# Feed-forward of a two-layer encoder in float32: 18 of 22 tile pairs by seven half-size products

## The chip, the cores and the metric

One core of one Trainium2 chip. The time is the device time of one execution in microseconds; 2875.93 us is the median of three runs of the kernel before (2875.4 to 2876.94).

## The reference

A two-layer encoder step over 544 columns (512 prompt and 32 sample tokens), 1024 features, all in float32. Each layer has two feed-forwards, a token mixer, an attention into a memory, and four layer norms. The feed-forward, which the change rewrites:

```python
def swiglu(x, w_in, w_out):
    gate, up = jnp.split(x @ w_in, 2, axis=-1)
    return (jax.nn.silu(gate) * up) @ w_out
# in trunk_layer, first and last of four blocks
x = layer_norm(ALPHA * x + 0.5 * swiglu(x, lw['w_ffn1_in'], lw['w_ffn1_out']), g[0], b[0])
```

w_in is 1024 x 5632 (22 tiles of 128 gate columns and 22 of up), w_out 2816 x 1024.

## The kernel before, in words

Activations lie with features on the partitions: a feature tile is 128 partitions by T = 544 columns, used in two halves of TH = 272. Every float32 operand is split into a high part (fp32r) and the rest, so that a product is three matmuls: high times high, low times high, high times low. `part` (L386) runs them for the tiles of a weight chunk: for each 128 x 128 block both halves with the activations' high part and both with their low part, all with the weights' high part, and then, behind a second wait, the weights' low part: 8 blocks x 2 halves x 3 = 48 matmuls a chunk.

**Weights.** All weights stream through five slots in chunks of 128 x 1024 (512 KB), in the order of PHASES. SyncE issues the transfer of chunk j when chunk j - 5 has been used (semaphores `w_used`). ScalarE copies a landed chunk WR to its high part WH, GpSimd subtracts WL = WR - WH in place (L374), TensorE uses both. Each of these queues runs strictly in the order of the program, with semaphores between them.

**Feed-forward.** `ffn_in` (TensorE L509, ScalarE L1147, VectorE L1683) makes the 22 tiles of the hidden layer, each from two chunks: gate and up. The first four chunks run as a `quad` (L427) that follows the layer norm column by column; the other 20 pairs run in a loop. ScalarE takes silu of the gate tile from PSUM, VectorE multiplies by the up tile from PSUM and splits the product into HH and HL (`gated`, L1676). `ffn_out` (L568, L1218, L1700) then makes eight output tiles one after the other, each from all 22 hidden tiles, packed into 22 chunks; VectorE adds each to the residual Y (`residual`, L1571) and keeps running sums for the norm. Only the last output row is split so that the first half of the columns goes ahead (SPLIT); the two other projections with a norm behind them, wo and co, split their last two rows.

**Layer norm** (L1185, L1581) runs half by half on VectorE and ScalarE while TensorE does the second half of the last rows and, behind `x_ready`, the next `quad`.

PSUM has eight banks, in four pairs b = 0 to 3; `bank_free[b]` counts how often a pair has been emptied, and `freed` (L302) gives the count to wait for.

Of the kernel before, what the change touches and what calls it, by code (L numbers as in the profile page):

```python
# [20 lines left out]
F32 = mybir.dt.float32  # L21
# [13 lines left out]
L = 2  # L35
# [14 lines left out]
PHASES = [("f1i", 44), ("f1o", 22), ("win", 11), ("vup", 2), ("mla", 4), ("gv", 2), ("ab", 24), ("cg", 10),  # L50
          ("memk", 8), ("memv", 8), ("wo", 8), ("cq", 8), ("co", 8), ("f2i", 44), ("f2o", 22)]
CBASE = {}
_t = 0
for _n, _c in PHASES:
# [15 lines left out]
USES = [{"f1i": 21, "f1o": 4, "win": 5, "memk": 2, "memv": 2, "wo": 3, "cq": 1, "co": 3, "f2i": 21, "f2o": 4},  # L70
        {"f1i": 21, "f1o": 3, "win": 4, "memk": 2, "memv": 2, "wo": 3, "cq": 1, "co": 2, "f2i": 21, "f2o": 3},
        {"f1i": 1, "win": 1, "cg": 4, "memk": 2, "cq": 1, "f2i": 1}, {"f1i": 1, "win": 1, "cg": 4, "memk": 2, "cq": 5, "co": 1, "f2i": 1}]
# [4 lines left out]
SPLIT = [(7,), (6, 7), (6, 7), (7,)]  # L77
# [10 lines left out]
ENDS = [("f1o", m, 22 * m + 21) for m in range(7)]  # L88
# [4 lines left out]
ENDS += [("f2o", m, 22 * m + 21) for m in range(7)]  # L93
INSIDE = [(n, m) for n, m, t in ENDS if t % 8 != 7]
ENDS = {(n, m): t for n, m, t in ENDS}

# [13 lines left out]
NAME = ("f1o", "wo", "co", "f2o")  # L110


CO_PAIR = (3, 0, 1, 0, 1, 0, 1, 0)


def build(nc, io):
    with ExitStack() as ctx:
# [44 lines left out]
        HH = place("HH", FC * T, F32R)  # L162
        HL = place("HL", FC * T, F32R)
        end = at[0]
        assert end <= nc.sbuf_top
# [96 lines left out]
        def ch(c, h):  # L262
# [8 lines left out]
        names = ("const_in small_in x_in0 x_in1 x_in2 x_in3 x_hi x_ready x_done mem_in mem_hi mem_ready mem_st "  # L271
                 "group_end h_ready y_upd y_sq q_add sums_ok sums_hi stats_ready half_mm y_last sq_last st_s st_q st_rd var rstd ln_d y_fin "
                 "hist_in caches_in gla_in pooled pool_mm pool_hi pool_lo kr_ready krp_ok krot_mm "
                 "rq_sq rq_mm rq_v rq_r ck_in latr_hi lat_ready tanh_r gq_ok z_in z_mm z_abs z_l B_ok eb_ok kdE kd_sub kd_ok "
                 "kdt_mm kdt_ok ds_mm ds_rd sb_ok lv_e lv_x lv_E lv_mm lv_sel o_mm o_ok o_sq o_ms o_v o_r o_y o_hi o_lo "
                 "v_mm v_a v_d qh_mm qh_ok q_mm k_mm qk_ok gv_mm vt_ok sc_mm mx_ok exp_ok p_ok pt_mm pt_a pt_d pv_mm pv_hi pv_lo "
                 "ta_ok pl_mm pl_rd tb_ok ml_mm ml_rd smp_mm smp_sel tc_ok m_ok mx_hi mx_lo "
# [42 lines left out]
        def qk_read(l, kind, i):  # L320

            return S["qk_ok"], l * len(QK) + QK.index((kind, i)) + 1

# [55 lines left out]
        def _(pe):  # L379
# [129 lines left out]
            def ffn_in(l, name, n, between=None):  # L509
                quad(l, name, n, XH, XL, between)  # L510
                settle(pe)
                with pe.Fori(0, 4) as q:
                    for u in range(5):
                        for e in (0, 1):
                            j = CBASE[name] + 4 + 2 * u + e
                            pe.wait_ge(bank_free[e], l * UL[e] + UBASE[e][name] + q * 5 + u + 2)
                            s = j % SLOTS
                            n_ = l * ROUNDS + j // SLOTS + 2 * q
                            pe.wait_ge(hi_ready[s], n_ + 1)
                            tiles = chunk_tiles(2 * e, XH, XL)  # L520
                            for i, outs, first, last in tiles:
                                w = WH[s][:, i * 128:(i + 1) * 128]
                                for out, xh, xl in outs:
                                    mm(out, w, xh, first, False)
                                for out, xh, xl in outs:
                                    mm(out, w, xl, False, False)
                            pe.wait_ge(lo_ready[s], n_ + 1)
                            for i, outs, first, last in tiles:
                                w = WL[s][:, i * 128:(i + 1) * 128]
                                for out, xh, xl in outs:  # L530
                                    m = mm(out, w, xh, False, last)
                            m.then_inc(w_used[s], 1)

# [32 lines left out]
            n_of = {"f1o": 0, "wo": 1, "co": 2, "f2o": 3}  # L566

            def ffn_out(l, name, n, f):  # L568
                def ready(t):
                    pe.wait_ge(S["h_ready"], f * FC + t + 1)  # L570
                for m in range(KC):
                    u = m % 2
                    pe.wait_ge(*freed(l, u, name, m // 2))
                    tiles = [(22 * m + k, halves(2 * u, HH, HL, k), k == 0, k == FC - 1) for k in range(FC)]
                    if m < KC - 1:
                        span(l, name, tiles, ready if m == 0 else None)
                    else:
                        for b in (2, 3):
                            pe.wait_ge(bank_free[b], l * UL[b] + UBASE[b]["f1i" if name == "f1o" else "f2i"] + 2)
                        parts = [(CBASE[name] + c, [(t % 8, *rest) for t, *rest in tiles if t // 8 == c])  # L580
                                 for c in range(tiles[0][0] // 8, 22)]
                        part(l, *parts[0], w_used[parts[0][0] % SLOTS])
                        for j, now in parts[1:]:
                            part(l, j, of(0, now), S["half_mm"] if j == parts[-1][0] else None)
                        norm_sums(n)
                        second_half(l, n_of[name], parts[1:])

            def proj_rest(l, name, n, H, Lo, start):
# [4 lines left out]
                parts = [(CBASE[name] + m, chunk_tiles(2 * pair(name, m)[0], H, Lo)) for m in SPLIT[n_of[name]]]  # L593
                for m, (j, tiles) in zip(SPLIT[n_of[name]], parts):
                    b, use = pair(name, m)
                    pe.wait_ge(*freed(l, b, name, use))
                    part(l, j, of(0, tiles), S["half_mm"])
# [1768 lines left out]
```

## Time and profile before

| | |
|---|---|
| runs | 2875.4, 2876.94, 2875.93 us, median 2875.93 |
| span of the profiled execution | 2872.9 us |
| busy: PE, DVE, ACT, POOL | 2841.5, 1069.4, 940.7, 1080.6 us |
| matmuls | 22522 |
| chain that ended last | PE 92%, DVE 3% |
| DMA | 257.08 MB, mean 89 GB/s |

PE is TensorE's matmuls, PEld its weight loads, which run beside them; DVE is VectorE, ACT ScalarE, POOL GpSimd, SP SyncE. Ends of matmuls are modelled, so that neighbouring ones overlap in the record; the distance of their starts is their rate. A releaser behind "<-" is the work that ended an engine's idle time.

### The profile page before, as it was taken

To read this page: it belongs to the slowest core of one execution; us is meant where nothing else is said; L and a number is where in the kernel's file an instruction comes from. 1 tells how busy PE (TensorE), PEld (TensorE's weight loads), DVE (VectorE), ACT (ScalarE), POOL (GpSimd) and SP (SyncE) were. 2 spreads that over 40 slices of the span, in tenths; PEclk is the share of its full clock that TensorE was granted. 3 is DMA by queue.
4 is the path that set the end of the run, shared out by engine and by line. 5 is a ranking of instruction groups with operands and counts; after the bars stand their busy time and mean duration, and the time that the engine had idled before them with its cause. 6 is when DMAs were issued, how large, how long until landed. Compare 5 with 4: busy or idle time off the path is not lost.

```text
span 2872.9 us, 53835 instructions
## 1 busy us (share of the span) xinstructions
PE 2841.5 (99%) x22522; PEld 2751.0 (96%) x22522; DVE 1069.4 (37%) x1910; ACT 940.7 (33%) x1428; POOL 1080.6 (38%) x451
## 2 busy tenths in 40 slices
PE   8999999999999999999999999999999999999997
PEld 8999999799999899999999999987999998999997
DVE  3111255655436451112341111566555364511113
ACT  3222244522335352222342222444223353522223
POOL 3433324134372233334343333331343723333431
PEclk9999999999999999999999999999999999999999
DMA  4222222122362122222222222221223521222222
GB/s 159 86 87 88 89 67 93 45 89 90 96 206 74 52 81 88 85 84 87 88 85 87 88 88 89 84 84 39 87 90 103 198 67 58 82 84 86 87 89 69
DMA packets 75705, 257.08 MB, mean 89 GB/s; under 512 B 10704, under 2 KB 15696, under 8 KB 74256
## 3 DMA queue, kind: packets, MB, share of 16 engines
q1 hardware_dynamic: 68432, 240.66, 26.5%
q10 hardware_dynamic: 7104, 13.94, 1.3%
q8 instruction: 133, 2.18, 0.3%
q14 instruction: 36, 0.29, 0.0%
HBM read 246.70 MB, written 7.87 MB: 89 GB/s over the span
## 4 chain that ended last, share of the span: by engine, by line
PE 92%; DVE 3%; DVEq 2%; issue 1%; ACT 1%; DMA 0%; ACTq 0%; PEldq 0%
PE PS L384 91%; DVEq L1640 1%; DVE Y L1560 1%; PE PS L737 1%; ACT LNT L1099 0%; DVE O L1563 0%; DVE XL L1560 0%; PE PS L1036 0%; DVE LNT L1563 0%; DVEq L1890 0%; DVE LNT L1601 0%; DVEq L2098 0%; DVE P L1898 0%; DVE LNT L1610 0%; DMA WR<-in_w 0%
## 5 line engine op out<-in xcount | busy, mean ns | idle before, releaser
L374 POOL TENSOR_TENSOR WL<-WR,WH 128x1024 fp32r<-128x1024 f32 x445 | 1075.4, 2424 | 1736.0 <-ACT WH L1099 1735.8
L384 PE MATMUL PS<-XH,WH 128*128 128x272 f32 x4192 | 924.8, 291 | 11.8 <-DVE XL L1560 11.1
L384 PE MATMUL PS<-XL,WH 128*128 128x272 f32 x4192 | 916.0, 288 | 0.0
L384 PEld LDWEIGHTS PS<-XH,WH 128*128 128x128 f32 x4192 | 678.2, 188 | 21.4 <-issue 9.4
L1099 ACT ACTIVATE WH<-WR 128x1024 fp32r<-128x1024 f32 x450 | 473.9, 1056 | 678.4 <-DMA WR<-in_w 668.4
L384 PEld LDWEIGHTS PS<-XL,WH 128*128 128x128 f32 x4192 | 679.1, 189 | 0.8 <-issue 0.5
L384 PE MATMUL PS<-XH,WL 128*128 128x272 f32 x4192 | 643.4, 288 | 0.0
L384 PEld LDWEIGHTS PS<-XH,WL 128*128 128x128 f32 x4192 | 571.9, 188 | 0.0
L1560 DVE TENSOR_TENSOR LNT<-LNT,PS 128x544 f32<-128x544 f32 x88 | 63.5, 721 | 783.0 <-PE PS L384 749.6
L1099 ACT ACTIVATE LNT<-PS 128x544 f32<-128x544 f32 (+4 forms) x174 | 102.3, 598 | 718.7 <-PE PS L384 703.3
L384 PE MATMUL PS<-HL,WH 128*128 128x272 f32 x1408 | 299.0, 289 | 0.0
L384 PE MATMUL PS<-HH,WH 128*128 128x272 f32 x1408 | 298.0, 288 | 0.0
L384 PEld LDWEIGHTS PS<-HH,WH 128*128 128x128 f32 x1408 | 225.9, 189 | 0.2
L384 PEld LDWEIGHTS PS<-HL,WH 128*128 128x128 f32 x1408 | 224.6, 188 | 0.2
L1563 DVE SCALAR_TENSOR_TENSOR Y<-PS,Y 128x544 f32<-128x544 f32 (+1 forms) x76 | 47.8, 634 | 422.4 <-PE PS L384 422.2
L384 PE MATMUL PS<-HH,WL 128*128 128x272 f32 x1408 | 197.2, 288 | 0.0
L384 PEld LDWEIGHTS PS<-HH,WL 128*128 128x128 f32 x1408 | 184.5, 188 | 0.0
L1560 DVE TENSOR_TENSOR Y<-Y,LNT 128x272 f32<-128x272 f32 x256 | 118.4, 499 | 15.8 <-ACT LNT L1099 3.7
L1099 ACT ACTIVATE LNT<-LNT 128x272 f32<-128x272 f32 (+3 forms) x64 | 36.6, 572 | 173.7 <-DVEq L1991 106.2
L1560 DVE TENSOR_TENSOR LNT<-LNT 128x544 f32<-128x544 f32 (+3 forms) x76 | 79.6, 1047 | 27.9 <-ACT LNT L1099 25.7
L1099 ACT ACTIVATE Y<-Y,SMALL 128x272 f32<-128x272 f32 x128 | 77.0, 602 | 4.0 <-DVE Y L1560 3.7
L1099 ACT ACTIVATE XH<-Y,SMALL 128x272 fp32r<-128x272 f32 x112 | 68.6, 612 | 26.4 <-DVE Y L1560 18.6
(246 smaller groups left out, 2902.2 us busy)
## 6 DMA issues: line engine op xcount, KB each, us to landing
WR<-in_w SPq DMA_DIRECT2D x450, 512.0 KB, 3.5
MRAW<-in_mem ACTq DMA_DIRECT2D x2, 1024.0 KB, 4.8
MKs<-in_memk_in ACTq DMA_DIRECT2D x2, 1024.0 KB, 7.2
MVs<-in_memv_in ACTq DMA_DIRECT2D x2, 1024.0 KB, 11.1
out_mem_k<-MKp ACTq DMA_DIRECT2D x2, 1024.0 KB, 6.7
out_mem_v<-MVp ACTq DMA_DIRECT2D x2, 1024.0 KB, 9.0
out_y<-Y SPq DMA_DIRECT2D x3, 544.0 KB, 3.0
Y<-in_x ACTq DMA_DIRECT2D x2, 544.0 KB, 6.6
```

The costliest lines, as they stand in the source:

```text
L374: pool.tensor_tensor(WL[s][:, :], WR[s][:, :], WH[s][:, :].bitcast(F32), ALU.subtract).then_inc(lo_ready[s], 1)
L384: return pe.matmul(out, lhsT, rhs, start=start, stop=stop, skip_group_check=True)
L737: pe.transpose(PS[:, 3 * e + bank, o + (i - kb) * 128:o + (i - kb + 1) * 128], p[:, po:po + 128], IDENT)
L1099: return act.activation(out, in_, func, **kw)
L1560: return ve.tensor_tensor(out, a, b, op)
L1563: return ve.scalar_tensor_tensor(out, a, sc, b, op0, op1)
L1640: ve.drain()
```

## The change

In a feed-forward the first four pairs stay as they were. For the other 18 the pair of weight tiles [gate; up], each cut into two halves of its 1024 inputs, is a 2 x 2 block matrix A (a11, a12 gate; a21, a22 up), and the activations, cut by inputs and by columns, another, X. Their product is formed from seven half-size products (P1 to P7) of sums of blocks, in place of eight. VectorE makes the sums of the weights per pair (a11 - a21, a21 + a22 in place of a21, and two more) and once per feed-forward those of X, ScalarE and VectorE split them into high and low parts, and GpSimd makes the low parts of the up and gate chunks, now behind the sums. The seven products' results are combined by VectorE (RSUM, UA, CPAIR, C22) before silu and the product.

The output chunks no longer follow all of the hidden layer. Hidden tiles form four groups of KS = 4, 5, 5 and 8; the partial sums of the first three are made by output chunks that stand after single input pairs (ORDER: after pairs 4 to 7, 9 to 13 and 14 to 18) and are added to Y from the bank pairs 2 and 3; the last group's eight chunks end the feed-forward, with the last two rows split in halves. HH and HL hold eleven tiles instead of 22. Loops over pairs and over chunks are written out. Two semaphores of cache loads are merged and one wait (`vt_ok`) goes. The host packs the chunks in the new order.

```diff
-SPLIT = [(7,), (6, 7), (6, 7), (7,)]
+SPLIT = [(6, 7)] * 4
+PLAIN = 4
+KS = (4, 5, 5, 8)
+H0 = (0, 4, 9, 14)
+HN = 11
+ORDER = []
+for _g, _ks in enumerate((range(4, 9), range(9, 14), range(14, 22))):
+    for _c, _i in enumerate(_ks):
+        ORDER.append(("in", _i, 0))
+        if _c < KS[_g]:
+            ORDER.append(("out", _g, _c))
...
 @block.gpsimd
-            with pool.Fori(1, L * ROUNDS) as q:
-                for s in range(SLOTS):
-                    pool.wait_ge(hi_ready[s], q + 1)
+                    if j in pair_of:
+                        pool.wait_ge(*weights_summed(l, *pair_of[j], 2))
+                    pool.wait_ge(hi_ready[s], n + 1)
                     pool.tensor_tensor(WL[s][:, :], WR[s][:, :], WH[s][:, :].bitcast(F32),
                                        ALU.subtract).then_inc(lo_ready[s], 1)
...
 @block.tensor
+            def product(l, bank, hi, lo, o, xh, xl, k0, width, x0, first, last, then=None):
...
+                pe.wait_ge(hi_sem, hi_n)
+                for k in range(4):
+                    w = wh[:, o + k * 128:o + (k + 1) * 128]
+                    mm(out, w, xh[:, xs[k]], first and k == 0, False)
+                    mm(out, w, xl[:, xs[k]], False, False)
+                pe.wait_ge(lo_sem, lo_n)
+                for k in range(4):
+                    m = mm(out, wl[:, o + k * 128:o + (k + 1) * 128], xh[:, xs[k]], False, last and k == 3)
...
+            def seven(l, name, i):
...
+                pe.wait_ge(*freed(l, 1, name, use))
+                product(l, 2, up_hi, up_lo, 0, TX, TL, 0, TH, 0, True, True, S["ff_mm"])
+                product(l, 3, sum_hi, sum_lo, 0, TX, TL, 4, TH, 0, True, True, S["ff_mm"])
+                pe.wait_ge(*freed(l, 0, name, use))
+                product(l, 0, gate_hi, gate_lo, 0, XH, XL, 0, T, 0, True, True, S["ff_mm"])
+                product(l, 1, sum_hi, sum_lo, 512, TX, TL, 8, TH, 0, True, True, S["ff_mm"])
+                pe.wait_ge(*part_formed(l, name, i, "r"))
+                product(l, 2, sum_hi, sum_lo, 1024, XH, XL, 4, T, TH, False, True, S["ff_mm"])
+                product(l, 3, up_hi, up_lo, 512, TX, TL, 12, TH, 0, False, True, w_used[su])
+                pe.wait_ge(*copied(l, name, i, "p1"))
+                product(l, 0, gate_hi, gate_lo, 512, XH, XL, 4, T, 0, False, True, w_used[sg])
+
+            def out_chunk(l, name, g, c, f):
+                K = KS[g]
...
+                m0, m1 = c * 8 // K, (c * 8 + 7) // K
+                for m in range(m0, m1 + 1):
+                    b = 2 + m % 2
+                    ps = [p for p in range(c * 8, c * 8 + 8) if p // K == m]
+                    if ps[0] % K == 0:
+                        pe.wait_ge(*freed(l, b, name, 2 + 4 * g + m // 2))
...
 @block.scalar, ffn_in
+                    for i in range(PLAIN, FC):
+                        act.wait_ge(*product_done(l, name, i, "p5"))
+                        f(PB, PS[:, 2, 0:TH], ACT.Copy).then_inc(S["ff_copy"], 1)
+                        act.wait_ge(*product_done(l, name, i, "p1"))
+                        f(PA, PS[:, 0, 0:TH], ACT.Copy).then_inc(S["ff_copy"], 1)
+                        if i + 1 < FC:
+                            gate_hi(i + 1)
+                            up_hi(i + 1)
+                            sums_hi_(i + 1)
...
+                        f(LNT[2][:, 0:TH], PS[:, 0, 0:TH], ACT.Silu).then_inc(bank_free[0], 1)
+                        act.wait_ge(*freed(l, 1, name, use + 1))
+                        f(LNT[2][:, TH:T], C12, ACT.Silu).then_inc(S["ff_copy"], 1)
+                        act.wait_ge(*part_formed(l, name, i, "h"))
+                        f(HH[:, hidden(i)], LNT[3], ACT.Copy).then_inc(S["ff_copy"], 1)
+                        if i + 1 < FC:
+                            out_hi(i + 1)
...
 @block.vector, ffn
+                    def sums(i):
...
+                        if i > PLAIN:
+                            ve.wait_ge(*product_done(l, name, i - 1, "p3"))
+                        tt(SR[:, 0:512], a11, a21, ALU.subtract)
+                        ve.drain()
+                        tt(a21, a21, a22, ALU.add).then_inc(S["ff_sum"], 1)
+                        ve.drain()
+                        tt(SR[:, 512:1024], a21, a11, ALU.subtract)
+                        ve.drain()
+                        tt(SR[:, 1024:1536], a12, SR[:, 512:1024], ALU.subtract).then_inc(S["ff_sum"], 1)
+                    def sums_lo(i):
+                        ve.wait_ge(*sums_high(l, name, i))
+                        tt(SL[:, :], SR[:, :], SH[:, :].bitcast(F32), ALU.subtract).then_inc(S["ff_lo"], 1)
+                    plain(0)
+                    plain(1)
+                    features()
+                    sums(PLAIN)
+                    plain(2)
+                    sums_lo(PLAIN)
+                    plain(3)
+                    for kind, a, c in ORDER:
+                        if kind == "out":
...
+                                    stt(two(y), banks2(4 + 2 * (m % 2)), 0.5 / ALPHA, two(y), ALU.mult,
+                                        ALU.add).then_inc(bank_free[2 + m % 2], 1)
+                            continue
...
+                        tt(RSUM, PB, PS[:, 3, 0:TH], ALU.add).then_inc(S["ff_part"], 1)
...
+                        tt(UA, PA, PS[:, 1, 0:TH], ALU.add).then_inc(S["ff_part"], 1)
+                        if a + 1 < FC:
+                            sums(a + 1)
+                        ve.wait_ge(w_used[s], n + 2)
+                        tt(two(CPAIR), UA.unsqueeze(1).to_broadcast([128, 2, TH]), PS[:, 2:4, 0:TH],
+                           ALU.add).then_inc(bank_free[1], 1)
+                        if a + 1 < FC:
+                            sums_lo(a + 1)
+                        tt(C22, RSUM, UA, ALU.add)
+                        ve.wait_ge(*freed(l, 0, name, use + 1))
+                        ve.wait_ge(*copied(l, name, a, "c12"))
+                        tt(LNT[3], CUP, LNT[2], ALU.mult).then_inc(S["ff_part"], 1)
+                        ve.wait_ge(*copied(l, name, a, "h"))
+                        tt(HL[:, hidden(a)], LNT[3], HH[:, hidden(a)].bitcast(F32), ALU.subtract).then_inc(S["h_ready"], 1)
```

## Rows read from the trace of the kernel before

**Rows 1.** The page: busy time and share of each engine; shares of the chain.

```profile
PE 2841.5 (99%) x22522; PEld 2751.0 (96%) x22522; DVE 1069.4 (37%) x1910; ACT 940.7 (33%) x1428; POOL 1080.6 (38%) x451
...
PE 92%; DVE 3%; DVEq 2%; issue 1%; ACT 1%; DMA 0%; ACTq 0%; PEldq 0%
```

**Rows 2.** Chain in order of time, feed-forward: start us, us, what.

```profile
1040.12 385.62 PE PS L384 x3064
```

**Rows 3.** The page's DMA issues: count, KB each, us to landing.

```profile
WR<-in_w SPq DMA_DIRECT2D x450, 512.0 KB, 3.5
```

**Rows 4.** TensorE in order of time: start us, us, count.

```profile
2855.72 1.17 PE L384 MATMUL PS<-HH,WL 128*128 128x272 f32 x8
```

**Rows 5.** Groups by form: count, busy us, mean ns of one, idle before.

```profile
L374 POOL TENSOR_TENSOR WL<-WR,WH 128x1024 fp32r<-128x1024 f32 x445 | 1075.4, 2424 | 1736.0 <-ACT WH L1099 1735.8
...
L1099 ACT ACTIVATE WH<-WR 128x1024 fp32r<-128x1024 f32 x450 | 473.9, 1056 | 678.4 <-DMA WR<-in_w 668.4 <-issue 7.5 <-DVE MVp L2117 2.2
...
L1560 DVE TENSOR_TENSOR LNT<-LNT,PS 128x544 f32<-128x544 f32 x88 | 63.5, 721 | 783.0 <-PE PS L384 749.6 <-ACT LNT L1099 33.4
...
L1560 DVE TENSOR_TENSOR HL<-LNT,HH 128x544 f32 x80 | 58.1, 726 | 11.7 <-issue 0.3
...
L1099 ACT ACTIVATE LNT<-Y 128x544 f32<-128x544 f32 x52 | 34.0, 654 | 74.8 <-DVEq L1575 74.7
...
L1560 DVE TENSOR_TENSOR SUMS<-LNT,SUMS 128x1088 fp32r<-128x1088 f32 x8 | 10.3, 1293 | 10.7 <-ACT SUMS L1099 10.7
...
L1560 DVE TENSOR_TENSOR LNT<-LNT 128x272 f32<-128x272 f32 x16 | 7.1, 442 | 1.2
...
L1099 ACT ACTIVATE CQ<-PS 128x272 fp32r<-128x272 f32 x16 | 6.4, 398 | 34.5 <-PE PS L384 34.2
...
L1099 ACT ACTIVATE MMH<-MRAW 128x2048 fp32r<-128x2048 f32 x2 | 3.8, 1901 | 0.0
```

**Rows 6.** POOL, DVE and ACT in order of time, 394 to 403 us.

```profile
395.25 2.40 POOL L374 TENSOR_TENSOR WL<-WR,WH 128x1024 fp32r<-128x1024 f32 x1 [4.56 <-ACT WH L1099]
...
395.86 2.37 DVE L1560 TENSOR_TENSOR LNT<-LNT 128x544 f32<-128x544 f32 x1 [3.08 <-ACT LNT L1099]
...
398.31 1.11 ACT L1099 ACTIVATE SUMS<-LNT 128x1088 fp32r<-128x1088 f32 x1 [2.59 <-DVEq L1625]
...
399.57 1.29 DVE L1560 TENSOR_TENSOR SUMS<-LNT,SUMS 128x1088 fp32r<-128x1088 f32 x1 [1.34 <-ACT SUMS L1099]
...
400.46 2.66 POOL L374 TENSOR_TENSOR WL<-WR,WH 128x1024 fp32r<-128x1024 f32 x1 [2.81 <-ACT WH L1099]
...
401.71 0.44 DVE L1563 SCALAR_TENSOR_TENSOR Y<-PS,Y 128x272 f32<-128x272 f32 x1 [0.85 <-PE PS L384]
```

**Rows 7.** POOL and DVE in order of time, 35 to 49 us.

```profile
35.63 12.54 POOL L374 TENSOR_TENSOR WL<-WR,WH 128x1024 fp32r<-128x1024 f32 x5 [15.11 <-ACT WH L1099]
...
40.78 2.77 DVE L1560 TENSOR_TENSOR HL<-LNT,HH 128x544 fp32r<-128x544 f32 x1
```

**Rows 8.** ACT and POOL in order of time, start of a feed-forward.

```profile
1052.82 0.63 ACT L1099 ACTIVATE LNT<-PS 128x544 f32<-128x544 f32 x1 [0.22 <-PE PS L384]
...
1057.76 12.51 POOL L374 TENSOR_TENSOR WL<-WR,WH 128x1024 fp32r<-128x1024 f32 x5 [3.98 <-ACT WH L1099]
```

**Rows 9.** TensorE in order of time, first and last matmuls.

```profile
7.77 0.43 PE L384 MATMUL PS<-XL,WH 128*128 128x272 f32 x1
...
10.94 0.43 PE L384 MATMUL PS<-XL,WH 128*128 128x272 f32 x1
...
2858.09 0.62 PE L384 MATMUL PS<-LNT,CST 128*128 128x272 f32 x2
```

**Rows 10.** Stretch behind the last matmul: us, PE busy, granted clock, DMA.

```profile
2861.00:2861.50 0.50, 0.00 (x0) 0.95 0.33 113
```

**Rows 11.** Ends of f1o and wo: us, PE busy (count), granted clock, DMA.

```profile
380.00:430.00 50.00, 49.05 (x378) 1.00 0.19 58
860.00:910.00 50.00, 49.72 (x380) 1.00 0.18 54
```

More of the change, by code:

```diff
@@ L106 @@
 SM_W = 456
-NAME = ("f1o", "wo", "co", "f2o")
+NAME = ("f1", "wo", "co", "f2")
+FF_PAIR = ((2, 14), (3, 14), (0, 20), (1, 20), (0, 21), (1, 21), (0, 22), (1, 22))
 CO_PAIR = (3, 0, 1, 0, 1, 0, 1, 0)
@@ L507, in quad @@
                             one(i, 1, c, w_used[(j0 + i) % SLOTS] if c == KC - 1 else None)
[L509 to L532, printed above, removed]
             def norm_sums(n):
@@ L564, in second_half @@
                     part(l, j, of(1, tiles), w_used[j % SLOTS])
[L566 to L576, printed above, removed]
-                    else:
[L578 to L586, printed above, removed]
@@ new lines, in _ @@
+            n_of = {"f1": 0, "wo": 1, "co": 2, "f2": 3}
+            def product(l, bank, hi, lo, o, xh, xl, k0, width, x0, first, last, then=None):
+                (wh, hi_sem, hi_n), (wl, lo_sem, lo_n) = hi, lo
+                out = PS[:, bank, 0:TH]
+                xs = [slice((k0 + k) * width + x0, (k0 + k) * width + x0 + TH) for k in range(4)]
+                pe.wait_ge(hi_sem, hi_n)
[6 more added lines that the diff above has]
+                    m = mm(out, wl[:, o + k * 128:o + (k + 1) * 128], xh[:, xs[k]], False, last and k == 3)
+                if then is not None:
+                    m.then_inc(then, 1)
@@ L588, in proj_rest, with proj_end @@
+            def proj_end(l, name, n, parts, bank):
+                for m, (j, tiles) in zip((6, 7), parts):
+                    pe.wait_ge(*bank(m))
+                    part(l, j, of(0, tiles), S["half_mm"])
+                norm_sums(n)
+                second_half(l, n_of[name], parts)
             def proj_rest(l, name, n, H, Lo, start):
@@ L592, in proj_rest @@
                     gemm(l, CBASE[name] + m, chunk_tiles(2 * b, H, Lo))
[L593 to L597, printed above, removed]
-                norm_sums(n)
-                second_half(l, n_of[name], parts)
+                parts = [(CBASE[name] + m, chunk_tiles(2 * pair(name, m)[0], H, Lo)) for m in (6, 7)]
+                proj_end(l, name, n, parts, lambda m: freed(l, pair(name, m)[0], name, pair(name, m)[1]))
             def rms_stats(b, sq):
@@ L2288, in layout @@
     for n, wi, wo in (("f1", "w_ffn1_in", "w_ffn1_out"), ("f2", "w_ffn2_in", "w_ffn2_out")):
-        w[n + "i"] = groups(a[wi]).reshape(L, 2, FC, 128, -1).transpose(0, 2, 1, 3, 4).reshape(L, 2 * FC, 128, -1)
-        w[n + "o"] = packed(tiles_of(a[wo]).transpose(0, 1, 3, 2, 4))
+        gu = groups(a[wi])
+        out = tiles_of(a[wo]).transpose(0, 1, 3, 2, 4)
+        parts = [packed(out[:, :, H0[g]:H0[g] + KS[g]]) for g in range(3)]
+        chunks = [gu[:, p % 2 * FC + p // 2] for p in range(2 * PLAIN)]
+        for kind, i, c in ORDER:
+            chunks += [gu[:, FC + i], gu[:, i]] if kind == "in" else [parts[i][:, c]]
+        last = packed(np.stack([out[:, m, H0[3] + k] for m, k in TAIL_ORDER], 1))
+        w[n] = np.concatenate([np.stack(chunks, 1), last], 1)
     cuts = np.cumsum([0, 256, 256, 256, 32, 128, 128, 256, 16, 256, 3072])
```

332 lines of the change are left out of this document (240 added, 92 removed).

## The prediction

> **What bounds the kernel now.** I read the page's line of busy times first, then its chain: TensorE (PE) is busy 99% of the span and holds 92% of the chain that ended last, while VectorE (DVE), ScalarE (ACT) and GpSimd (POOL) are busy 33 to 38% [rows 1]. The chain in order of time shows what that is in a feed-forward: 3064 matmuls in one piece of 385.62 us, 0.1259 us each, with no wait for anything [rows 2]. Weights land 3.5 us after their issue [rows 3], and five slots are open. So the time is the number of matmuls times 0.1259 us, as long as PE never waits. Taking matmuls away wins in full only if what is put on the other three engines comes round in time; the question is the length of that round, not its busy time.
>
> **What goes.** A pair has 96 matmuls now and 7 x 12 = 84 after. 18 pairs in each of four feed-forwards: 4 x 18 x 12 = 864 matmuls, times 0.1259: -108.8 us. The new products put twelve matmuls in a row into one bank, the plain tiles alternate two. That costs nothing: eight into one bank took 1.17 us with 0.29 for one, (1.17 - 0.29)/7 = 0.126 [rows 4]. Unrolled loops, merged semaphores and the dropped vt_ok wait I cost at nothing: they lie where nothing waits.
>
> **What comes: the round.** Pair b's weight sums need the buffer that pair a's third-last product (P3) reads, so count from t = 0, the end of P3 of pair a. Durations by operation and size are in [rows 5]; sizes between them by straight line (DVE 512: 0.69, DVE 1536: 1.76, ACT 1536: 1.48). Handing over from ACT to DVE took 0.15 (398.31 + 1.11 to 399.57) [rows 6]; I take that from PE too.
> One thing stretches it. A DVE operation with both inputs in SBUF doesn't run beside a POOL one: one of 544, 0.73 alone, started 0.61 after a POOL operation and took 2.37, ending 0.58 after it; one reading PSUM, 0.44, ran inside a POOL operation unharmed [rows 6]. With POOL back to back a DVE operation gets in after one POOL operation: 2.77 instead of 0.73 [rows 7].
> - DVE makes the four sums, 4 x 0.69 and three drains of 0.08: t = 0.15 to 3.15. POOL, which now waits for the sums, makes the up chunk's low part, 2.4: 3.25 to 5.65.
> - ACT makes the sums' high part to 4.7; DVE's subtraction for their low part meets POOL and ends at 5.65 + 1.76 - 0.15 = 7.25. POOL's second low part: 7.25 to 9.65.
> - DVE's short sum C22 is held by that one, 9.95; the product of the two halves, 0.72, to 10.75; ACT's copy to HH, 0.65, to 11.45; DVE's HL 0.73 to 12.3.
> The round x, from the end of P3 to the end of HL, is 12.3 us. Without the POOL overlap the same steps give 9.4 (SL 6.6, C22 7.05, product 7.85, copy 8.55). Bounds: 9.4 and, if each of some fifteen hand-overs costs 0.1 more, 13.8. I take 12.3, since the overlap follows from the order in which both queues are written.
> After a pair with an output chunk PE reaches the next P3 at 10 x 1.51 = 15.1; DVE is ready about 2.0 after x, at 14.3. No wait there, but only 0.8 us to spare.
>
> **Where it is too late: the bank of an output chunk.** DVE empties the banks of an output chunk only after HL of the pair before it. With K = 4 or in chunks 0, 2 and 4 of K = 5 the bank wanted was emptied a chunk earlier. But chunk 1 of K = 5 holds the end of m = 1, all of m = 2 and the start of m = 3, and m = 3 wants the bank of m = 1, which ended in this same chunk; chunk 3 does the same with m = 6 and m = 4. PE gets there after P4, P2 (3.02) and 42 or 36 matmuls: at 8.31 or 7.55. DVE empties the bank at x + 0.9 = 13.2. It waits 4.9 and 5.65 us. Two such chunks in two groups of four feed-forwards: 8 x 10.55 = 84 us (in general 16x - 112.5). Nothing else runs on PE then: its queue stands behind that wait.
>
> **Pairs with no output chunk between.** 8 to 9, 19 to 20, 20 to 21. P3 of b needs the sum RSUM, which stands on DVE behind HL: x + 0.6 = 12.9, or x + 1.3 where ACT converts another chunk before it copies P5 (8 to 9, 20 to 21), against 6 x 1.51 = 9.06. 3.85 + 4.55 + 4.55 = 12.95, times four: 52 us (12x - 96).
>
> **The start of a feed-forward.** From the end of the first four chunks (s = 0 lies 18 matmuls, 2.27 us, after ACT took the first result at 1052.82, and POOL starts on chunk 5 at s = 2.7 [rows 8]): DVE's four feature sums (1.29 each, two behind a POOL operation) end at 12.7; their low part, 2 x 2.4 behind ACT, at 17.7; the first weight sums, held once by POOL, at 23.1; then the hidden tile of pair 2 between the low parts of up and gate, 29.2; the sums' low part 31.0. PE ends the plain pairs at 192 x 0.1259 = 24.2 and wants that low part at about 27.1. 3.9 and 0.4 for the up chunk's low part: 4 x 4.3 = 17 us. Bounds: 0 (without POOL in the way all is some 6 us earlier) and 30.
>
> **The clock.** At the kernel's start fourteen matmuls stood 0.226 us apart (7.77 to 10.94), nearly twice 0.1259: TensorE at 1.2 GHz. The first sixteen so cost 0.1 us more each; with the few behind them I take 1.9 us for one such spell [rows 9]. After the last matmul (2858.09 to 2858.7) the granted clock fell to 0.5 by 2861.0 to 2861.5 [rows 10]. The sixteen bank waits are longer than that. No row shows a fall in mid-kernel, so between 0 and 16 x 1.9 = 30 us; I take ten falls, 19 us.
> The Trainium skill, "TensorE: Matmul & The Clock Gate", section "HAM oscillation — how this bites in real kernels", says that a wait in every tile sends the clock down in every tile; by it all sixteen fall and the sum is 11 us more. No run here shows which.
>
> **The ends.** The last two output rows are now split in halves, as in wo. The stretch of 50 us around wo's end has 380 matmuls and 0.28 us of idle PE, that of f1o 378 and 0.95 [rows 11]: about even. In the last norm the halves of two rows leave PE less to do behind the first half's norm. I take +2, bounds -3 and +5.
>
> **Sum.** -108.8 + 84 + 52 + 17 + 19 + 2 = +65. The profiled execution's span is 2872.9; the median of the runs is 2875.9, 3.0 more. 2872.9 + 65 + 3.0 = 2941 us.
>
> **Rivals.**
> - *The other side: DVE and POOL get past each other, x = 9.4.* Bank waits 16 x 9.4 - 112.5 = 38, missing chunks about 20 (there POOL's low parts set P3, 10.7 against 9.06), start 0, no stall long enough for the clock, ends 2: -49, 2827 us. It decides where 28x = 208.5 + 106.8, x = 11.3, if start and clock cost nothing, and near 10 if they cost 36. For it: POOL is busy only some 7 of 17 us of a period. Against: SL and C22 fall exactly into the two low parts that wait for the same sums.
> - *The round is longer, x = 13.8.* Then the pairs with a chunk wait too, 0.7 us at 24 of 40 places: -108.8 + 178 + 18 + 38 = +125, 3001 us. For it: I gave every hand-over its shortest time. Against: nothing in the rows is that slow.
> - *In between, x about 10.9 or with half the bank waits:* within some 6 us of before.
>
> **Chances.** Forecast 0.62 (its own range 2895 to 2985); round without overlap 0.17; longer round 0.13; in between 0.08, of which 0.02 faster, 0.03 the same, 0.03 slower. A measurement of this kernel tells some 0.2% (6 us) from no change. Faster 0.17 + 0.02 = 0.19, the same 0.03, slower 0.78. The range leaves out most of the fast rival and a little of the slow one: 2850 to 3005.
>
> **What would show it.** In the changed profile: PE about 864 matmuls fewer; in 16 places per run PE idle for about 5 us inside an output chunk, ended by DVE's Y from PSUM; P3's wait for RSUM of 1 to 2 us in three places per feed-forward; DVE's SL and C22 at 2 to 3 us instead of 1.8 and 0.44; the granted clock at 0.5 behind some of the waits. No idle at the bank waits, or a C22 of 0.44 us, would make it wrong, as would a PE that waits in every pair.

## The result, and the profile after

The changed kernel takes 2976.3 us (median of 4 runs, 2974.75 to 2977.62), the kernel before 2875.66 beside it (4 runs, 2875.26 to 2876.94): ratio 1.035, 95% interval 1.0336 to 1.0365. It is 100.6 us slower; 65 were forecast. By the spans of the profiled executions, 2975.8 against 2872.9, the difference is 102.9, and it is this one that is taken apart below.

First the page's line of busy times of the kernel after, which answers to [rows 1]: busy us, share of the span, instructions.

```profile
PE 2805.1 (94%) x21690; PEld 2698.1 (91%) x21690; DVE 1793.6 (60%) x2602; ACT 1154.1 (39%) x1800; POOL 1192.9 (40%) x451
```

TensorE has 832 matmuls fewer but is busy only 36 us less, and its share fell from 99 to 94%. Two things have to be found: who makes it wait, and why so many fewer matmuls take nearly as long. The first is answered by the view of what PE waited for, kernel after: us in total, times, longest.

```profile
PE PS L487 <- DVE Y L1742: 83.3, 16, 5.9
PE PS L487 <- DVE LNT L1739: 27.2, 26, 1.5
PE PS L487 <- DVE SL L1739: 19.9, 4, 5.0
PE PS L487 <- POOL WL L477: 12.2, 24, 0.6
```

Sixteen waits for Y are the sixteen banks of the forecast, four for SL the starts, LNT and WL but for a few tenths the places without an output chunk. All the lines of this view together give 156.1 us; in the kernel before they give 16.3. How a bank wait comes about is seen on all engines in order of time, kernel after, one round from the end of P3 (start us, us, what, idle time before it and what ended that):

```profile
171.84 0.69 DVE L1739 TENSOR_TENSOR SR<-WR,WR 128x512 f32<-128x512 f32 x1 [1.18 <-PE PS L487]
...
174.94 6.24 POOL L477 TENSOR_TENSOR WL<-WR,WH 128x1024 fp32r<-128x1024 f32 x2 [4.93 <-DVE SR L1739]
177.30 3.87 POOL L477 TENSOR_TENSOR WL<-WR,WH 128x1024 fp32r<-128x1024 f32 x1
...
176.53 2.43 DVE L1739 TENSOR_TENSOR SL<-SR,SH 128x1536 fp32r<-128x1536 f32 x1 [1.04 <-ACT SH L1245]
...
178.88 2.60 DVE L1739 TENSOR_TENSOR LNT<-LNT 128x272 f32<-128x272 f32 x1
181.69 0.73 DVE L1739 TENSOR_TENSOR LNT<-LNT 128x544 f32<-128x544 f32 x1 [0.22 <-issue]
...
183.25 0.72 DVE L1739 TENSOR_TENSOR HL<-LNT,HH 128x544 fp32r<-128x544 f32 x1 [0.83 <-ACT HH L1245]
183.89 1.35 DVE L1742 SCALAR_TENSOR_TENSOR Y<-PS,Y 128x544 f32<-128x544 f32 x2
...
184.66 0.59 PE L487 MATMUL PS<-HH,WH 128*128 128x272 f32 x1 [4.79 <-DVE Y L1742]
```

POOL's two low parts run from 174.94 to 181.18; the second POOL row is the second of them by itself. POOL and DVE take turns, as forecast: SL waits until the first low part is out (about 177.3) and ends at 178.96; the second low part waits for SL and so is 3.87 long, where the first took 2.4; C22 (128x272) waits for that one, takes 2.60 and ends 0.3 behind it, and only then come the product, HL and Y. PE stood for 4.79 us until the first Y. The groups by form give the whole run (count, busy us, mean ns of one, idle before):

```profile
L1739 DVE TENSOR_TENSOR LNT<-LNT 128x272 f32<-128x272 f32 x88 | 194.9, 2214 | 1.2
L1739 DVE TENSOR_TENSOR SL<-SR,SH 128x1536 fp32r<-128x1536 f32 x72 | 180.7, 2510 | 70.5 <-ACT SH L1245 70.5
```

The 88 of the first row are 72 C22 and the 16 of the same form that the kernel before has too, 442 ns each [rows 5]. Without these a C22 takes (88 x 2214 - 16 x 442)/72 = 2610 ns, six times its length alone.

The second question is answered by a table of stretches of 2 us, kernel after, around that same wait: us, PE busy and its matmuls, granted clock, DMA.

```profile
184.00:186.00 2.00, 1.34 (x6) 0.50 0.00 0
186.00:188.00 2.00, 2.00 (x10) 0.50 0.29 47
188.00:190.00 2.00, 2.00 (x10) 0.50 0.57 215
190.00:192.00 2.00, 2.00 (x15) 0.79 0.00 0
```

Behind the wait the granted clock is 0.50, 1.2 of 2.4 GHz: ten matmuls in 2 us where sixteen fit. It is back at full speed some 6 us later. In the kernel before no row showed a fall inside the kernel.

### The profile page after: what moved, and what is told of

Same layout as the page of the kernel before. It is cut to its first block, busy times and chain, and to the rows that moved or that the text cites. A ratio compares the mean times of both kernels' runs of the same rounds, so it can differ in the third digit from the quotient of the medians.

```text
span 2975.8 us, 53467 instructions
## 1 busy us (share of the span) xinstructions
PE 2805.1 (94%) x21690; PEld 2698.1 (91%) x21690; DVE 1793.6 (60%) x2602; ACT 1154.1 (39%) x1800; POOL 1192.9 (40%) x451
## 4 chain that ended last, share of the span: by engine, by line
PE 75%; DVE 12%; DVEq 7%; ACT 3%; issue 2%; DMA 0%; ACTq 0%; POOL 0%; PEldq 0%
PE PS L487 74%; DVE SR L1739 2%; DVEq L1951 2%; DVE SL L1739 2%; ACT SH L1245 1%; DVE LNT L1739 1%; DVEq L1819 1%; DVE Y L1739 1%; DVE TR L1739 1%; DVEq L1869 1%; DVE WR L1739 1%; ACT HH L1245 1%; ACT LNT L1245 1%; PE PS L885 1%; DVE Y L1742 1%
## 5 line engine op out<-in xcount | busy, mean ns | idle before, releaser
L487 PE MATMUL PS<-XH,WH 128*128 128x272 f32 x2464 | 601.1, 293 | 9.8 <-DVE XL L1739 9.0
L487 PE MATMUL PS<-XL,WH 128*128 128x272 f32 x2464 | 590.7, 289 | 0.0
L487 PEld LDWEIGHTS PS<-XH,WH 128*128 128x128 f32 x2464 | 428.0, 190 | 18.7 <-issue 9.3
L487 PE MATMUL PS<-XH,WL 128*128 128x272 f32 x2464 | 428.7, 289 | 5.2 <-POOL WL L477 5.2
L487 PEld LDWEIGHTS PS<-XL,WH 128*128 128x128 f32 x2464 | 428.7, 190 | 0.8 <-issue 0.5
L487 PE MATMUL PS<-HH,WH 128*128 128x272 f32 x1408 | 306.8, 295 | 83.3 <-DVE Y L1742 83.3
L487 PEld LDWEIGHTS PS<-XH,WL 128*128 128x128 f32 x2464 | 356.1, 189 | 7.6 <-POOL WL L477 7.6
L1739 DVE TENSOR_TENSOR LNT<-LNT 128x272 f32<-128x272 f32 (+1 forms) x216 | 292.0, 1352 | 21.4 <-issue 16.2
L1245 ACT ACTIVATE LNT<-PS 128x272 f32<-128x272 f32 (+4 forms) x318 | 139.4, 447 | 382.0 <-PE PS L487 367.4
L1739 DVE TENSOR_TENSOR SL<-SR,SH 128x1536 fp32r<-128x1536 f32 x72 | 180.7, 2510 | 70.5 <-ACT SH L1245 70.5
L487 PE MATMUL PS<-TX,WH 128*128 128x272 f32 x576 | 161.2, 305 | 11.3 <-DVE LNT L1739 11.3
```

The lines of the kernel that those rows point to most:

```text
L487: return pe.matmul(out, lhsT, rhs, start=start, stop=stop, skip_group_check=True)
L1245: return act.activation(out, in_, func, **kw)
L1739: return ve.tensor_tensor(out, a, b, op)
```

## The experiments

Every changed kernel but the filler (e3) has the same 21690 matmuls. But for some 15 us, most of them behind the last matmul, its span splits in two: waits of PE (the sum of all lines of the view of waits) and PE's busy time, which among these kernels differs almost only by how many matmuls ran at the lower clock. The table serves all that follows; its last column is the mean granted clock.

| kernel | median us | span | PE busy | PE waits | clock |
|---|---|---|---|---|---|
| before | 2875.7 | 2872.9 | 2841.5 | 16.3 | 0.998 |
| after | 2976.3 | 2975.8 | 2805.1 | 156.1 | 0.976 |
| e1 banks early | 2851.4 | 2849.4 | 2765.8 | 69.0 | 0.991 |
| e2 SL first | 2971.9 | 2971.5 | 2804.8 | 152.1 | 0.978 |
| e3 filler | 2943.7 | 2938.3 | 2832.1 | 91.7 | 0.993 |
| e4 quarters | 2944.3 | 2946.0 | 2805.0 | 126.2 | 0.975 |
| e5 C22 early | 2951.2 | 2949.9 | 2800.1 | 135.1 | 0.978 |
| e9 gate late | 2928.9 | 2926.5 | 2790.8 | 121.1 | 0.985 |
| e17 = e1 + RSUM early | 2833.8 | 2831.6 | 2760.0 | 57.2 | 0.994 |
| e178 = e17 + start | 2812.9 | 2810.3 | 2752.7 | 43.1 | 0.998 |
| e1578 = e178 + C22 early | 2810.5 | 2808.0 | 2752.8 | 40.7 | 0.997 |
| e15789 = e1578 + gate late | 2815.9 | 2814.4 | 2754.4 | 45.5 | 0.997 |

**e1: are the bank waits the loss?** The bank that is wanted again within its own chunk is emptied behind CPAIR, before SL, and no longer behind HL:

```
+                        if AFTER[a] is not None and AFTER[a][0] == "out":
+                            g_, c_ = AFTER[a][1:]
+                            for m in range(KC):
+                                if early(g_, c_, m):      # ends in chunk c_, and m + 2 starts there too
+                                    empty(g_, m)
                         if a + 1 < FC:
                             sums_lo(a + 1)
...
-                                if ((m + 1) * KS[a] - 1) // 8 == c:
+                                if ((m + 1) * KS[a] - 1) // 8 == c and not early(a, c, m):
```

> VectorE empties the bank that chunks 1 and 3 of the groups with K = 5 want again inside the same chunk before it makes the sums' low part SL (some 5 us after P3) and no longer behind HL. Theory (a round of 12.3 us on VectorE, ScalarE and GpSimd is late at the banks, and each stop lowers the clock): the 16 waits of 4.8 to 5.9 us go (83.3 us of idle and some 2.6 of restarts), with them 16 of the 21 falls of the clock at 2.3 us each (37): about -123, 2853 us, faster than the kernel before. Rival 1 (the round only moves the wait: with a chunk between two pairs it has 0.8 us to spare): waits of 1 to 3 us come up at the next P3 in the 16 places, -60, 2916. Rival 2 (the seven products themselves run slower on TensorE than the plain ones): the waits go, but less than half of the 123 comes back.

Measured: 2851.4 us, ratio to before 0.9917 (0.99 to 0.9933). PE's waits, kernel e1:

```profile
PE PS L487 <- DVE LNT L1739: 24.8, 25, 1.8
PE PS L487 <- DVE SL L1739: 20.0, 4, 5.1
PE PS L487 <- POOL WL L477: 10.4, 20, 0.6
```

The line of Y is gone, and nothing took its place. The span fell by 126.4: 87.1 of waits and 39.3 of busy time. So each bank wait cost not only its 5.2 us but 39.3/16 = some 2.5 more of slow matmuls behind it. One place in DVE's queue turns the change from 100 us slower to 24 faster than before.

**e3: the clock by itself.** The waits stay, but PE runs 32 matmuls into a free bank in each; nobody reads them.

```
+                    if ps[0] % K == 0 and (m - 1) * K > 8 * c:
+                        pe.wait_ge(*part_formed(l, name, a, "u"))
+                        for _ in range(32):
+                            x = hidden(H0[g])
+                            mm(PS[:, 1, 0:TH], WH[j % SLOTS][:, 0:128], HH[:, x.start:x.start + TH], True, True)
                     if ps[0] % K == 0:
                         pe.wait_ge(*freed(l, b, name, 2 + 4 * g + m // 2))
```

> In each of the 16 waits for a bank TensorE first does 32 matmuls (4.0 us) into a PSUM bank that is free then and whose result nobody reads; the wait itself stays. Theory (a stop lowers the clock, and that costs by itself): the banks are emptied at the same time, idle shrinks from 83 to about 20 us, 16 falls of the clock go: -37, 2939 us. Rival (the half clock costs nothing, since TensorE would wait for the round anyway): 0, 2976 us. Rival 2 (the falls come from something else than the stops): falls remain, 2976 us or more.

Measured: 2943.7 us, 32.6 less than without the filler, by spans 37.5. 16 x 32 = 512 matmuls at 0.126 are 64.5 us, and the waits fell by 64.4, so PE was held just as long. Without the filler's share PE is busy 2832.1 - 64.5 = 2767.6 instead of 2805.1: 37.5 us, near e1's 39.3. The granted clock still fell behind one of the sixteen waits, where 1.9 us of idle were left (0.50 from 225.2 to 227.2). The slow matmuls come from PE standing idle, and they are a cost beside the wait.

**e2: the start of a feed-forward.** SL of the first pair is put ahead of the split of plain tile 2 into HH and HL.

```
-                    plain(2)
-                    sums_lo(PLAIN)
+                    plain(2, lambda: sums_lo(PLAIN))     # between the product and its split
                     plain(3)
```

> At the start of a feed-forward VectorE makes the first pair's SL right after it has multiplied plain pair 2 (which frees the bank), and splits that tile into HH and HL afterwards. Theory: the four waits for SL (19.9 us) go and so do the four falls of the clock behind them (2.4 each, 10): about -30, 2946 us, and at most 0.5 us of waiting for GpSimd's low part is left. Rival (GpSimd's low parts of up and gate are as late as SL): the wait moves to them, -10 or less.

Measured: 2971.9 us, only 4.4 less. DVE, and the PE wait that it ended, in order of time, kernel e2:

```profile
58.02 2.44 DVE L1739 TENSOR_TENSOR SL<-SR,SH 128x1536 fp32r<-128x1536 f32 x1 [0.86 <-ACT SH L1245]
60.54 2.46 DVE L1860 CAST HH<-LNT 128x544 fp32r<-128x544 f32 x1
63.08 2.77 DVE L1739 TENSOR_TENSOR HL<-LNT,HH 128x544 fp32r<-128x544 f32 x1
...
66.74 0.45 DVE L1860 CAST HH<-LNT 128x544 fp32r<-128x544 f32 x1
...
68.39 0.59 PE L487 MATMUL PS<-XH,SH 128*128 128x272 f32 x1 [3.35 <-DVE LNT L1739]
```

The wait of 5 us for SL is gone, but RSUM of the first pair stands behind tiles 2 and 3 in DVE's queue, both stretched by POOL, and PE waits 3.35 us for that. I had asked only where SL stands, not what stands ahead of the next thing PE wants.

**e4, e5, e9: is the round long because DVE waits for POOL?** Three kernels take the overlap apart without taking an operation of DVE away. e4 cuts POOL's low parts of the pair chunks into four pieces of 256 columns:

```
-                    pool.tensor_tensor(WL[s][:, :], WR[s][:, :], WH[s][:, :].bitcast(F32),
-                                       ALU.subtract).then_inc(lo_ready[s], 1)
+                    for q in range(4 if j in pair_of else 1):
+                        w = slice(q * 256, (q + 1) * 256) if j in pair_of else slice(0, 1024)
+                        r = pool.tensor_tensor(WL[s][:, w], WR[s][:, w], WH[s][:, w].bitcast(F32), ALU.subtract)
+                    r.then_inc(lo_ready[s], 1)
```

> GpSimd makes the low parts of a pair's two chunks in four pieces of 256 columns each; everything else stays. Theory (12.3 instead of 9.4 us because VectorE's SL and C22 wait for whole GpSimd operations of 2.4 us): VectorE gets in after a piece of 0.6 us, SL ends near 6.9 and C22 near 7.9, the round is 10.5 to 10.9 us; 28 us less per us of round: -39 to -50, and if the shorter stops no longer lower the clock up to 37 more: 2890 to 2937 us. Rival (each GpSimd operation has a fixed price of several tenths of a us, or four short ones hold VectorE four times): low parts take 3 us or more, the up chunk's low part is later, 2960 to 3000 us.

Measured: 2944.3 us, 32 less, short of what the theory expected. The groups by form, and DVE in order of time in one round, kernel e4:

```profile
L479 POOL TENSOR_TENSOR WL<-WR,WH 128x1024 fp32r<-128x1024 f32 x303 | 746.8, 2476 | 1029.0 <-ACT WH L1247 1029.0
L479 POOL TENSOR_TENSOR WL<-WR,WH 128x256 fp32r<-128x256 f32 x576 | 595.9, 1071 | 535.8 <-DVE SR L1741 535.8
...
168.35 0.69 DVE L1741 TENSOR_TENSOR SR<-WR,WR 128x512 f32<-128x512 f32 x1 [1.18 <-PE PS L489]
...
175.12 0.98 DVE L1741 TENSOR_TENSOR LNT<-LNT 128x272 f32<-128x272 f32 x1
...
178.11 1.02 DVE L1741 TENSOR_TENSOR HL<-LNT,HH 128x544 fp32r<-128x544 f32 x1 [0.83 <-ACT HH L1247]
```

C22 falls from 2.60 to 0.98 us: it is let in after a short piece. The round, from the first sum to the end of HL, is 10.78 us instead of 12.13, as the theory has it, and the bank waits fall by 21.5 to 61.8. SL is no longer waited for at the starts (19.9 before), and waits for LNT fall by 15.7. But eight pieces with their waits for DVE take 8.6 us on the mean where the two whole parts of the round above took 6.24, so the low parts come later, and PE's waits for POOL rise from 12.2 to 39.3 us: the rival's price is there too. Busy time stays at 2805.0: the clock no longer falls at the starts, but now it does at the twelve places without an output chunk, behind waits for POOL of 2.5 us (0.50 from 142.5 to 144.5).

e5 moves C22 alone, from behind SL to ahead of the weight sums, where POOL stands idle:

```
                         ve.drain()
+                        tt(C22, RSUM, UA, ALU.add)
                         if a + 1 < FC:
                             sums(a + 1)
...
                             sums_lo(a + 1)
-                        tt(C22, RSUM, UA, ALU.add)
```

> The short sum C22 is moved from behind the sums' low part (SL) to ahead of the weight sums, where POOL is idle; nothing is added or taken away. Theory (two-input SBUF operations on DVE wait for POOL, so the round ends by POOL's second low part): C22 falls from 2.2 to about 0.5 us, but then the product of the two halves is the operation that POOL holds, and HL ends at most 0.4 us earlier: bank waits 77 to 84 us in 16 places, time 2968 to 2979. Rival (each held operation costs by itself): the round is 1.7 us shorter, bank waits 83 - 16 x 1.7 = 56, time about 2935 to 2949.

Measured: 2951.2 us, 25 less. DVE in order of time, kernel e5, one round:

```profile
168.81 0.44 DVE L1739 TENSOR_TENSOR LNT<-LNT 128x272 f32<-128x272 f32 x1
169.90 0.69 DVE L1739 TENSOR_TENSOR SR<-WR,WR 128x512 f32<-128x512 f32 x1 [0.65 <-PE PS L487]
...
174.57 2.42 DVE L1739 TENSOR_TENSOR SL<-SR,SH 128x1536 fp32r<-128x1536 f32 x1 [1.04 <-ACT SH L1245]
177.23 2.57 DVE L1739 TENSOR_TENSOR LNT<-LNT 128x544 f32<-128x544 f32 x1 [0.23 <-issue]
180.63 0.72 DVE L1739 TENSOR_TENSOR HL<-LNT,HH 128x544 fp32r<-128x544 f32 x1 [0.83 <-ACT HH L1245]
```

The mechanism is the theory's: C22 takes 0.44, and the product, 0.73 before, is now the one that POOL holds, 2.57. The numbers are neither's. From the start of the sums to the end of HL it is 11.45 us, against 183.97 - 171.84 = 12.13 after: 0.7 less. I had let C22 push the sums back; it fits into the time in which DVE waits for P3 anyway. Bank waits went from 83.3 to 72.7, those for LNT, most of them behind HL too, from 27.2 to 17.2, and busy time by 5.0.

e9 moves POOL's second low part instead: behind HL of the pair before, wherever an output chunk lies between.

```
+                    if j in pair_of and pair_of.get(j - 1) == pair_of[j]:
+                        name, i = pair_of[j]
+                        if i > PLAIN and AFTER[i - 1][0] == "out":
+                            pool.wait_ge(S["h_ready"], (2 * l + (name == "f2")) * FC + i)
                     pool.wait_ge(hi_ready[s], n + 1)
```

> POOL makes the low part of the gate chunk only after HL of the pair before, wherever an output chunk lies between (PE wants it some 13 us after P3 there); the same operations, only POOL's second low part is out of DVE's way. Theory (overlap): SL is still held by the up chunk's low part, but C22 takes 0.45 and the product 0.73 right behind it, HL ends about 2.1 us earlier: bank waits 83 to about 50 us in 16 places, about 3.1 and 3.9 each, the clock still falls behind most of them: -30 to -50, time 2926 to 2946. Rival (the round is a chain of hand-overs and POOL matters little): bank waits 78 or more, time within 8 us of 2976. Rival (the moved low part comes too late): new PE waits for POOL in 52 places, time above 2976.

Measured: 2928.9 us, 47 less, with the same operations on every engine. DVE in order of time, kernel e9, one round:

```profile
170.32 0.69 DVE L1743 TENSOR_TENSOR SR<-WR,WR 128x512 f32<-128x512 f32 x1 [1.18 <-PE PS L491]
...
175.00 2.43 DVE L1743 TENSOR_TENSOR SL<-SR,SH 128x1536 fp32r<-128x1536 f32 x1 [1.04 <-ACT SH L1249]
177.35 0.43 DVE L1743 TENSOR_TENSOR LNT<-LNT 128x272 f32<-128x272 f32 x1
178.00 0.73 DVE L1743 TENSOR_TENSOR LNT<-LNT 128x544 f32<-128x544 f32 x1 [0.21 <-issue]
179.56 0.72 DVE L1743 TENSOR_TENSOR HL<-LNT,HH 128x544 fp32r<-128x544 f32 x1 [0.83 <-ACT HH L1249]
```

SL is still held by the first low part; C22 and the product have their own lengths, and HL ends 9.96 us after the sums began instead of 12.13. The bank waits are 48.7 us in 16 places (theory: about 50), and busy time fell by 14.3, since less ran at the lower clock (0.985 on the mean against 0.976). A chain of hand-overs would have shown nothing here: the overlap is what stretches the round.

**e17 and e178: the other waits.** e17 stands on e1. Where no output chunk follows pair a, RSUM of the next pair and ACT's copy for it go ahead of a's product:

```
                         ve.drain()
+                        if no_chunk(a):
+                            r_sum(a + 1)
                         ve.wait_ge(*freed(l, 0, name, use + 1))
...
+                        if no_chunk(i):
+                            act.wait_ge(*product_done(l, name, i + 1, "p5"))
+                            f(PB, PS[:, 2, 0:TH], ACT.Copy).then_inc(S["ff_copy"], 1)
                         act.wait_ge(*part_formed(l, name, i, "h"))
```

> On top of the kernel whose banks are emptied early (2851 us): where no output chunk lies between two pairs, RSUM of the next pair (and ScalarE's copy for it) is put ahead of the product of the two halves of this pair. It reads PSUM, so POOL does not hold it. Theory: the P3 waits of 1 to 2 us in 12 places go, 24.8 us of waits for DVE's LNT fall to under 8; -15 to -25, time 2826 to 2836. Rival (another operand is as late: SL of the weight sums or POOL's low parts): the wait goes over to these, time 2845 or more.

Measured: 2833.8 us, 17.6 less than e1. Time as the theory has it; but LNT keeps 12.0 us in 15 places, not under 8, for a reason that e1578 shows below. e178 adds a new order at the start:

```
+                    tt(two(LNT[3]), two(LNT[2]), banks2(2), ALU.mult).then_inc(bank_free[1], 1)
+                    sums_lo(PLAIN)
+                    ve.drain()
+                    ve.tensor_copy(HH[:, hidden(2)], LNT[3])
+                    r_sum(PLAIN)
...
+                    tt(HL[:, hidden(2)], LNT[3], HH[:, hidden(2)].bitcast(F32), ALU.subtract).then_inc(S["h_ready"], 1)
+                    plain(3)
```

> The kernel before this one, and at the start of a feed-forward: the low part of the first weight sums goes ahead of the split of plain tile 2, and RSUM of the first pair ahead of HL of tile 2 and all of tile 3 (the order that failed had SL ahead but RSUM behind tile 3). Theory: the four waits of 5.0 us for SL and the clock falls behind them (2.3 each) go, nothing over 1 us takes their place: -20 to -29, time 2800 to 2815. Rival (DVE has too much to do there, whatever the order): waits of 2 us or more for RSUM at the first pair or for the hidden tiles at the first output chunk, a gain under 10 us.

Measured: 2812.9 us, 20.8 less than e17: waits 14.1 and busy time 7.3. What was missing in e2 was RSUM's place. No wait for SL is left, and the largest at a start is 0.9.

**e1578 and e15789: all together.** The edits are those shown, combined.

> All the moves that helped in one kernel: banks emptied early, RSUM of the next pair early, the new order at the start of a feed-forward, and C22 ahead of the weight sums. Against the kernel without the last (2813 us): C22 is no longer held by POOL in front of RSUM where no output chunk lies between, so waits for DVE's LNT fall from 15.5 us in 18 places to under 6, those for POOL's low parts stay near 14: time 2798 to 2806. Rival (another operand is as late there): the waits go to POOL's low parts or to SL, time 2809 to 2816.

Measured: 2810.5 us, ratio to before 0.9775 (0.9762 to 0.9789); e178 has 0.9784 (0.977 to 0.9797), so the two can't be told apart, and the gain of 7 to 15 us that I expected isn't there. The time is in the rival's range, but the waits went neither to POOL's low parts nor to SL. A group of PE by line, kernel e1578, says why:

```profile
L493 PE MATMUL PS<-TX,WH 128*128 128x272 f32 x576 | 150.8, 290 | 11.7 <-DVE LNT L1749 11.7
```

Of 13.5 us of waits for LNT, 11.7 stand ahead of P5 (TX with WH), not of P3: 12 times some 0.94 us for CPAIR, which frees P5's bank and stands behind the four weight sums. I had put all waits for LNT down to RSUM, because the view names an engine and a buffer and LNT is six things.

> The same, and POOL's gate low part after HL of the pair before where an output chunk lies between: DVE's product loses its 1.8 us of waiting for POOL in 52 places, HL ends some 1.4 us earlier. That move was worth 47 us alone, in the changed kernel. Theory (the length of the round costs only where PE waits at its end, and no such wait is left): within 4 us of the kernel without it. Rival (the overlap costs wherever it is): 6 us or more faster.

Measured: 2815.9 us, ratio 0.9791 (0.9777 to 0.9804), 5.3 more than e1578. The move that was worth 47 us is worth nothing once nobody waits at the end of the round. It costs a little: kernel e15789 has a wait at the second pair, where the gate's low part is now late,

```profile
80.83 0.77 PE L497 MATMUL PS<-XH,WL 128*128 128x272 f32 x4 [1.42 <-POOL WL L487]
```

and waits for POOL rise from 13.4 to 19.8. My bound of 4 us was just too narrow.

## Why the prediction was right, and which term was too small

The direction, the place and the mechanism held; the sum was 38 us short by spans. Term by term, forecast and measured:

| term | forecast | measured |
|---|---|---|
| matmuls removed | -108.8 | -108.8 (864; 32 others came, see ends) |
| bank waits | +84 | +83.3, in 16 places |
| no output chunk between | +52 | +39.4 (LNT 27.2, WL 12.2) |
| start | +17 | +19.9 |
| clock | +19 | +52.4 |
| ends | +2 | +7.6, less 2.8 of smaller waits |
| not found | | +11.9 |

**The round.** Forecast 12.3 us from P3's end to HL's end; measured 12.13 from the first sum, which starts some 0.2 behind P3. e4 and e9 show that the overlap makes it: 9.96 with one of the two low parts out of the way, as against 9.4 forecast with both gone.

**The banks** are right to the microsecond, and e1 shows that they and the clock behind them cost 126 us, more than the 103 by which the kernel was slower: the loss lay in one choice, DVE's place for the emptying, and not in the seven products.

**No output chunk between.** The places were right, the sort was not. I had one wait per place, at P3. Kernel after, one transition of PE in order of time:

```profile
357.30 0.39 PE L487 MATMUL PS<-TX,WH 128*128 128x272 f32 x1 [0.94 <-DVE LNT L1739]
359.12 0.77 PE L487 MATMUL PS<-TX,WL 128*128 128x272 f32 x4 [0.55 <-POOL WL L477]
362.98 0.76 PE L487 MATMUL PS<-XH,WL 128*128 128x272 f32 x4 [0.47 <-POOL WL L477]
366.13 0.39 PE L487 MATMUL PS<-XH,SH 128*128 128x272 f32 x1 [0.89 <-DVE LNT L1739]
```

There are four: for P5's bank, for the up chunk's low part, for the gate's, and last for RSUM. Each early one makes the last one shorter; together they are 2.8 to 3.5 us, less than my 3.85 and 4.55. That the term came out within 13 us is in part luck, since three of the four waits were not in it.

**The clock is the step that failed.** I took ten falls of 1.9 us out of sixteen waits, 19 us. The kernels after and e178 have the same matmuls, and their busy times differ by 2805.1 - 2752.7 = 52.4; their waits differ by 113.0, and 52.4 + 113.0 is 165.4 of the 165.5 between their spans. Step by step e1 takes 39.3 of it away, e17 5.8 and e178 7.3. These are not quite the shares of banks, places without a chunk and starts in the changed kernel: there the clock fell 21 times, behind all 16 banks, all four starts and one place without a chunk, but in e1 behind four such places. Half of the time for which PE ran at 0.50 in the trace of the kernel after is an estimate that needs no second kernel: 54 us, 41 behind the banks, 11 at the starts, 2 at that one place. Three things were wrong in the term: all sixteen bank waits bring a fall, not ten; one costs some 2.5 us, not 1.9, since the first-matmul spell of [rows 9] from which I took it was shorter than the 6 us seen at 184 to 191; and the four waits for SL, which I had myself put at 4.3 us each, were not in the count. The Trainium skill, "TensorE: Matmul & The Clock Gate", section "HAM oscillation — how this bites in real kernels", has a wait in every tile bring the clock down in every tile. The trace agrees with it, 16 of 16, against the choice that I made.

**The ends.** The norm's last matmuls now run for two rows in each of the ends of the feed-forwards. The groups of PE by line, kernel after, have

```profile
L487 PE MATMUL PS<-LNT,CST 128*128 128x272 f32 x112 | 29.3, 392 | 0.0
...
L487 PE MATMUL PS<-Y,CST 128*128 128x272 f32 x64 | 17.6, 395 | 0.0
```

where the kernel before had 96 in 25.6 us and 48 in 13.7: 32 more, 7.6 us. I judged this from two stretches of 50 us [rows 11] and did not count them.

**Not found: 11.9 us.** It is not the clock nor the long waits, as e178 shows, which has neither: -108.8 + 7.6 + (43.1 - 16.3) = -74.4 against -62.6 measured, 11.8 left there too. A part may be the restart behind each wait (a first matmul takes 0.39 where 0.29 is usual, in some 46 places of e178). The rest is open.

**The rivals.** That DVE and POOL get past each other is refuted by C22's 2.6 us. The longer round, 13.8, would have made the pairs with a chunk wait as well; no such wait is in the view. Its time, 3001, was nearer than it deserved.

## What to carry to other kernels

When work moves from the bound engine to others, work out when each result is wanted, not how busy the others are: here one operation in the wrong place of a queue decided between 100 us lost and 24 won, and reordering alone took the changed kernel to 2810.5 us, 2.3% below the kernel before. Price a stall of the tensor engine as the stall and the slow matmuls behind it, and count every stall of that kind. A view of waits names the engine that ended them; before you move something, look up which operation it was, and what stands behind the place to which you move it.

## What the runs showed of the hardware

- I had taken only DVE operations with two inputs in SBUF to be held by POOL. The copy from LNT to HH has one input, takes 0.45 us alone (66.74 in e2) and 2.46 beside POOL (60.54). RSUM, which reads PSUM, took 0.42 inside the same stretch of POOL in e178 (62.99). The Trainium skill, "SBUF — State Buffer", section "Who interferes with whom", counts copies and casts among those that can take the port pair shared with GpSimd; the trace agrees.
- The holding goes both ways: in the round shown first, the second low part took 3.87 us beside SL, where a whole part takes 2.4 without it. So the mean of 1.07 us for a piece of 256 columns in e4 is not its own length. The first three pieces of one round, which met no such DVE operation (kernel e4, count, ns min/median/max, first and last start):

```profile
L479 POOL TENSOR_TENSOR WL<-WR,WH x3: 738/745/747, 171.4 to 172.8; 128x256 fp32r<-128x256 f32 x3
```

  Four of them are 3.0 us, 1.24 times a whole part; with the waits for DVE it is 8 x 1.07 = 8.6 instead of 6.24, 1.4 times.
- The granted clock can fall behind two short waits. Kernel after, PE in order of time, and then its stretches of 2 us:

```profile
1192.19 0.39 PE L487 MATMUL PS<-TX,WH 128*128 128x272 f32 x1 [0.94 <-DVE LNT L1739]
1194.02 1.03 PE L487 MATMUL PS<-TX,WL 128*128 128x272 f32 x4 [0.55 <-POOL WL L477]
```

```profile
1192.00:1194.00 2.00, 1.27 (x8) 1.00 0.83 264
1194.00:1196.00 2.00, 1.98 (x10) 0.58 0.36 147
1196.00:1198.00 2.00, 2.00 (x11) 0.56 0.03 8
```

  The same two waits at 357.30 and 359.12 brought no fall. Of the twelve places without an output chunk, which all begin with such a pair of waits, only that one brought a fall in the kernel after; in e1 four did (0.50 to 0.54 in 146 to 148, 327 to 329, 2576 to 2578 and 2757 to 2759). Why one pair does and the other doesn't was not tried.
